# Weight tiles regrouped in SBUF, with one buffer shifted by 32 bytes, in a two-block transformer kernel

## The edit

The four split tiles are laid out as whi0, wlo0, whi1, wlo1 instead of whi0, whi1, wlo0, wlo1. Between wlo0 and whi1 stands a tensor of 16 bytes, which takes 32. `apart` shrinks from 704 to 696 bytes, which still takes 704. So whi0 and wlo0 begin at 0 modulo 128 as before, whi1 and wlo1 at 32, and all that comes after them, the activations among it, moves from 64 to 96: 96 bytes off buffer 0 and 64 off buffer 1. `raw0` and `raw1` stay. No instruction is changed, added or moved.

```diff
--- before.py
+++ after.py
@@ -168,9 +168,13 @@
 
 
         raw = [sb(f"raw{j}", [P, KC, MB]) for j in range(2)]
-        whi = [sb(f"whi{j}", [P, KC, MB], F32R) for j in range(2)]
-        wlo = [sb(f"wlo{j}", [P, KC, MB], F32R) for j in range(2)]
-        sb("apart", [P, 176])
+        whi, wlo = [], []
+        for j in range(2):
+            whi.append(sb(f"whi{j}", [P, KC, MB], F32R))
+            wlo.append(sb(f"wlo{j}", [P, KC, MB], F32R))
+            if j == 0:
+                sb("apart_buffers", [P, 4])
+        sb("apart", [P, 174])
         X = sb("X", [P, DC, S])
         SQ = sb("SQ", [P, DC, S])
         with ExitStack() as shared:
```

## What the kernel has to compute

```python
def memory_cross_attention(h, mem, w_q, w_k, w_v, w_o):
    q = (h @ w_q).reshape(B, S, MEM_HEADS, MEM_HEAD_DIM)
    ...
    return o @ w_o

def swiglu(h, w_gate, w_up, w_down):
    return (jax.nn.silu(h @ w_gate) * (h @ w_up)) @ w_down

def hybrid_layer(h, w_in, w_out, ...):
    proj = hn @ w_in
    ...
    u = causal_dwconv(hn @ w_up, conv_w, conv_b)
    gate, up = jnp.split(u, 2, axis=-1)
    y = (jax.nn.gelu(gate, approximate=True) * up) @ w_down
    return h + rms_norm_2(y, ffn_post_norm)
```

## The kernel as it stood

| | |
|---|---|
| time, median of 3 runs | 1192.29 us (1189.19 to 1194.34) |
| profiled execution | 1196.01 us, span 1194.2 us |
| TensorE matmul busy | 1144.7 us, 96% of the span, 9142 matmuls |
| TensorE weight load busy | 1088.0 us, 91% |
| VectorE busy | 876.8 us, 73% |
| ScalarE busy | 612.3 us, 51% |
| granted TensorE clock, mean | 0.99 |
| chain that ended last | PE 74%, DVE 17%, ACT 3%, issue 3%, DMA 1% |

### Its profile

How to read it: one execution, slowest core, us unless ns; L and a number is a source line. 1 busy time by engine, 2 the same in 40 slices (tenths; PEclk the granted TensorE clock), 3 DMA queues, 4 the chain that set the end, 5 groups by cost and what they waited for, 6 DMA issues and landing times.

```text
span 1194.2 us, 24046 instructions
## 1 busy us (share of the span) xinstructions
PE 1144.7 (96%) x9142; PEld 1088.0 (91%) x9142; DVE 876.8 (73%) x1480; ACT 612.3 (51%) x1072; POOL 64.3 (5%) x53
## 2 busy tenths in 40 slices
PE   9999999999999999998999999999979799999997
PEld 8988898999999999778989999999967599999997
DVE  6999886676666687556768666657897857999954
ACT  6754555544445544344445444454455745666542
POOL 0677000000000000000000000000000000000000
PEclk9999999999999999999999999999989989999999
DMA  8554443355555656124524555565553213455562
GB/s 286 177 189 164 141 162 121 128 191 190 196 188 199 212 188 226 63 72 162 207 70 170 189 189 195 177 212 196 210 181 107 71 41 124 172 183 198 181 212 106
DMA packets 32008, 198.42 MB, mean 166 GB/s; under 512 B 3776, under 2 KB 6080, under 8 KB 9024
## 3 DMA queue, kind: packets, MB, share of 16 engines
q1 hardware_dynamic: 29440, 193.09, 46.8%
q10 hardware_dynamic: 2496, 4.33, 1.1%
HBM read 194.12 MB, written 1.05 MB: 163 GB/s over the span
## 4 chain that ended last, share of the span: by engine, by line
PE 74%; DVE 17%; ACT 3%; issue 3%; DMA 1%; ACTq 0%; DVEq 0%; SPq 0%
PE acc L491 21%; PE acc L492 20%; PE acc L493 20%; DVE sc L1923 4%; PE acc L507 2%; DVE wlo L1456 2%; PE acc L774 2%; DMA raw<-weights 1%; PE acc L527 1%; DVE wlo L1451 1%; PE sc L738 1%; PE st L642 1%; PE tp L763 1%; ACT whi L1004 1%; DVE mx L1833 1%
## 5 line engine op out<-in xcount | busy, mean ns | idle before, releaser
L491 PE MATMUL acc<-Hhi,whi 128*128 128x256 f32 x1368 | 384.3, 281 | 5.3 <-DVE wlo L1456 5.2
L492 PE MATMUL acc<-Hlo,whi 128*128 128x256 f32 x1368 | 381.1, 279 | 0.0
L493 PE MATMUL acc<-Hhi,wlo 128*128 128x256 f32 x1368 | 381.1, 279 | 0.0
L1004 ACT ACTIVATE whi<-raw 128x1024 fp32r<-128x1024 f32 x160 | 169.4, 1059 | 335.1 <-PE acc L493 304.3
L1451 DVE TENSOR_TENSOR wlo<-raw,whi 128x1024 fp32r<-128x1024 f32 (+1 forms) x158 | 193.6, 1225 | 106.0 <-ACT whi L1004 105.6
L491 PEld LDWEIGHTS acc<-Hhi,whi 128*128 128x128 f32 x1368 | 257.8, 188 | 7.6 <-DVE wlo L1456 4.4
L493 PEld LDWEIGHTS acc<-Hhi,wlo 128*128 128x128 f32 x1368 | 258.7, 189 | 0.0
L492 PEld LDWEIGHTS acc<-Hlo,whi 128*128 128x128 f32 x1368 | 256.8, 188 | 0.2
L1456 DVE TENSOR_TENSOR wlo<-raw,whi 128x1024 fp32r<-128x1024 f32 (+1 forms) x158 | 193.3, 1223 | 1.6 <-ACT whi L1007 0.3
L491 PE MATMUL acc<-FH,whi 128*128 128x256 f32 x608 | 170.6, 281 | 5.2 <-DVE FH L2086 3.3
L493 PE MATMUL acc<-FH,wlo 128*128 128x256 f32 x608 | 169.5, 279 | 0.0
(11 more groups left out here) (356 smaller groups left out, 2007.5 us busy)
## 6 DMA issues: line engine op xcount, KB each, us to landing
raw<-weights SPq DMA_DIRECT2D x177, 1024.0 KB, 4.9
MEM<-mem_in SPq DMA_DIRECT2D x2, 1024.0 KB, 7.3
held<-weights SPq DMA_DIRECT2D x2, 1024.0 KB, 5.9
E<-A ACTq DMA_DIRECT2D x12, 128.0 KB, 2.4
X<-x_in ACTq DMA_DIRECT2D x4, 256.0 KB, 6.1
raw<-weights SPq DMA_DIRECT2D x4, 256.0 KB, 6.9
MEM<-consts ACTq DMA_DIRECT2D x2, 512.0 KB, 4.9
out<-MKV SPq DMA_DIRECT2D x4, 256.0 KB, 2.1
```

The source lines that it names most:

```text
L491: pe.matmul(dst, w, x, start=first, stop=False)
L492: pe.matmul(dst, w, xl, start=False, stop=False)
L493: return pe.matmul(dst, wl, x, start=False, stop=last)
L1004: act.activation(whi[j][:, 0:HALF, 0:width], raw[j][:, 0:HALF, 0:width], ACT.Copy).then_inc(hi_out, 1)
```

## Timing with the edit

Slower: a run takes 0.53% more time than it did.

The changed kernel takes 1201.72 us (median of 8, 1195.39 to 1206.52); beside it the kernel before took 1195.08 us (median of 8). The ratio is 1.0053, with a 95% interval of 1.0027 to 1.0079. A second series, taken with a later experiment, gave 1202.03 against 1191.91 us, ratio 1.0079 (1.0052 to 1.0106). The change makes the kernel slower by a little over half a per cent.

A forecast was written before the change was run, and what follows sets the result against it. TensorE was taken to bound the kernel, the time being split-product matmuls times pitch. Between -15 and +15 us around 1192 us, a lean of -2 us gave 1190 us, range 1176 to 1210.

The forecast's parts named there:

- TensorE bounds the kernel and the time is matmuls times pitch: Chain that ended last: split-product matmuls are 61%, so the time is their number times their pitch.
- Nothing but the pitch can change: No instruction changes; only a matmul's cost at another address moves time, elementwise passes on whi and wlo being off the path.
- There are two levels, 0.340 and 0.353 us per group of three, picked when a stage starts and then held: Split-product matmuls: 0.339 us per group from 260 to 380 us, 0.354 from 660 to 820; 30 us apart over 2162 groups.
- The change of distance at each tile makes the long pitch harder to keep, -2 us: Buffer 1 at 64 bytes, buffer 0 at 96: alternating may set or break the lock; slight lean to the shorter pitch.
- The kernel before stands in the middle, 15 us from either end: By the stretches shown, the kernel before lies about midway between all groups short and all long, 30 us apart.
- The other side: a distance of 96 always has the long pitch, 1207 us: Strongest counter-case: buffer 1's start of 32 or buffer 0's 96 always long or longer, nearly all groups 0.354 us; slower: 0.35.
- Two streams out of SBUF that run in one of two relative timings: Weights and activations lock into one of two timings when a stage starts; the address distance should shift which is met.

## Review

### Why the prediction was wrong

The main cause of the slowdown: with the change, the weights of buffer 0 lie 96 bytes from the activations modulo 128, and at that distance the matmuls that keep the weights still never reach the shorter of the two times from one start to the next (the pitches) that the kernel had. In two traces of the changed kernel all 55 undisturbed tiles of buffer 0 were long, 118.0 to 118.7 ns per matmul in all but one; with 64 bytes on both buffers, 32 (before), 47 and 42 of these 55 had 113.3 ns. With both buffers put at 96 bytes, the kernel took 1211.34 us against 1192.21 (ratio 1.0143), and with other starts at the same distance 1209.96 us; with the new order alone it took 1188.89, and with every start moved by 32 bytes but the distance kept, 1192.07.

Point by point:

- *TensorE bounds the kernel and the time is matmuls times pitch.* Right. The matmuls of the split product with still weights took 734.6 us in the mean of three traces with 64 bytes (738.0, 730.2, 735.7) and 746.4 us in the mean of two of the change (747.1, 745.7), as sums of all times from start to start under 130 ns. That is +11.8 us, beside medians that rose by 6.6 and 10.1 us. Those with streamed weights gave 0.7 us back (111.0 to 110.3 us); in the changed kernel their tiles of the buffer at 96 bytes had 116.3 to 117.7 ns, so the loss lies in the products with still weights.
- *Nothing but the pitch can change.* Right: the passes that make the low weights took 1218 and 1227 ns after, 1225 and 1223 before.
- *There are two levels, 0.340 and 0.353 us per group of three, picked when a stage starts and then held.* Right for a distance of 64 in the levels, and in part for the rest. The long pitch comes in at a pause, in 60 of 62 cases, but it also ends in mid-stream: 57 of 63 returns to the short pitch had no pause. So a pause can bring the long pitch on, and how long it then lasts may be what differs between executions; that isn't shown. The Trainium skill, "TensorE: Matmul & The Clock Gate", section "Back-to-back issue gap", has 262 cycles for 256 columns in the isolated case, an estimate of 109 ns at 2.4 GHz; these traces show no such pitch in straight tiles at full clock, but 113.3 ns or more.
- *The change of distance at each tile makes the long pitch harder to keep, -2 us.* This is the step that failed. It took both distances to be equal in kind, with a draw between two levels at either. The distance of 96 has no draw: it is always long, so half of the tiles are lost to the short pitch, whatever buffer 1 does. In the changed kernel the short share fell from 59% of the tiles (67 of 113 in the trace before) to 44% and 33%, and the time rose by 6.6 and 10.1 us instead of falling by 2. Nor does the change of distance free the other buffer from its long pitch: with the buffers swapped, the one at 64 bytes was long in 52 of 55 tiles.
- *The kernel before stands in the middle, 15 us from either end.* Mis-sized. That was one trace, of an execution of 1196.01 us where the kernel's median was 1192.29. The traces of the new order alone and of all starts 32 bytes on, which took 1188.89 and 1192.07 us, had 97 and 86 of 113 tiles short, and all at 96 costs 19 us, so the kernel before stands nearer to the short end, and evening out to half and half is a loss, not a draw.
- *The other side: a distance of 96 always has the long pitch, 1207 us.* The mechanism was the right one, named but held less likely. Its size was for both buffers, which the kernel with everything at 96 then showed, at 1211.34 us; the change puts only one buffer there, so a third to a half of that came: 19 us for both, 6.6 to 10.1 us for one.

Two streams out of SBUF that run in one of two relative timings was my reading of the levels. The records support that for straight tiles addresses matter by their difference, but they show a weight load 3 to 4 ns behind the start of each matmul at the short pitch and 2 to 5 ns at the long ones, so the collision itself is argued and not shown. Nor is the period of 128 bytes: only two distances were tried, 64 and 96, and modulo 64 they are 0 and 32, which would fit as well. On the same matter the Trainium skill, "TensorE: Matmul & The Clock Gate", section "Step-by-step: what each phase is for", says that loading the next weights doesn't steal SBUF read bandwidth from the running matmul. Here the pitch of the pair depends on the distance between their addresses, by 4.9 ns in 113.3, so the two operands aren't wholly independent of each other; that it is read bandwidth that is lost, no run shows. Open too is what ends a long stretch at 64 bytes, and why the buffer at 64 bytes was short in 50 and 37 of 58 tiles in the changed kernel and in 3 of 55 with the buffers swapped. The same kernel had 1378 and 1357 matmuls in the same 160 us of two executions.

### What to carry to other kernels

Where the profile shows one matmul at two pitches under a full clock, compute the distance of its two operands modulo 128 bytes, and look for pauses in front of the slow stretches, before touching the order of the work; traces at each distance, and the share of tiles at each pitch, say more than the median time. Here the distance that has both pitches beat the one that has only the long (1192.21 against 1211.34 us), and mixing the two distances can cost as much as the bad one alone (1209.01 us swapped, 1211.34 us all at 96). One trace of a kernel that draws its pitch is a sample: use several before saying where it stands.

### What the runs showed of the hardware

- At a full granted clock, a float32r matmul of 256 columns that streams activations past still weights, with its weight load, has a pitch of 113.3 or 117.8 ns where the activations begin 64 bytes behind the weights modulo 128, and of 118.0 to 118.7 ns (120.0 in two tiles) at 96 bytes. Starts of 0 or 32 for the weights and of 0, 64 or 96 for the activations make no difference beyond their distance. With the weights streamed past still activations the buffer at 96 bytes had 116.3 to 117.7 ns, and there two kernels with the same distance differed.
- A stretch at 64 bytes can keep its pitch for over 150 us, and the same stretch can have the other one in another execution. The long pitch came in at a gap of 180 ns or more between starts in 60 of 62 cases and ended without one in 57 of 63.
- With the split tiles of both buffers at 32 modulo 128, the elementwise passes on them took as long as at 0: 1062 and 1049 ns on ScalarE (1059 and 1045 before), 1222 and 1224 ns on VectorE (1225 and 1223 before).
